# A two-layer decoder trunk with mixture-of-experts stages: how an expert stage's outputs are added, summed and normed at its end

## The edit

- The rows of the first tile still come into Y and are added by VectorE. For tiles 1 to 3 GpSimd issues DMAs from `y_rows` straight onto X with an add (`accum_op`), the second block of a tile behind its first; GpSimd's own adds are gone.
- Sums for tile 0 are made and signalled in halves of 512 columns; VectorE adds and takes statistics half by half. In layer 0 the last step of its norm, the transposes and the waits of `v_tile` go by halves too.
- In layer 1, for tiles 1 to 3, TensorE adds X itself to the sums in PSUM (identity times X), and VectorE takes statistics and the first step of the norm from PSUM. The last tile's last step and its store go in two halves.
- In layer 0 the sums of tiles 1 and 2 come ahead of the mixer; that of tile 3 lies in tile 0 of the mixer. PSUM banks and the order of VectorE's work are new.
- TensorE's branch over the overflow code lies behind tile 0's sums, with a hint placed ahead of the last experts.

```diff
@@ -485,18 +484,19 @@
         TRB = (2, 0)
-        TRF = (2, 6, 2, 6)
-        SB = ((2, 4, 2, 6), (2, 4, 0, 6))
+        TRF = (2, 4, 0, 0)
+        SB = ((2, 4, 0, 2), (2, 4, 0, 6))
         LGB = (4, 2)
         IDA = (7, 3)
         IDR = (3, 7)
         NA = 3
 
         V_PARTS = (slice(0, 4), slice(4, NC))
-        VB = ((0, 4, 2, 0), (6, 4, 2, 6))
+        VB = ((6, 4, 6, 2), (0, 4, 6, 2))
 
         STORED = E - 2
-        FIRST_SUMS = ((0, 1), (0, 1, 2, 3))
+        SUMS = (NT + 1, 2 * NT)
+        NORMS = 2 * NT + 1
         LAG = 3
...
@@ -689,7 +689,8 @@
                     if turn == 1:
-                        dve.wait_ge(o.again, 1)
+                        nc.vector.memset(scr[layer]["gsum"][:, 0:1], 0.0).then_inc(o.again, 1)
+                        dve.wait_ge(o.again, 2)
 
...
@@ -758,26 +759,31 @@
...
-                        for t in FIRST_SUMS[layer]:
-                            ins = sum_of(layer, t)
-                        ins.then_inc(o.again, 1)
-
-            from_turn(1)
...
+            rounds, done = f"over{layer}_rounds", f"over{layer}_done"
+            pe.br_lt(pe.to_reg(load), T + 1, on_true=done, on_false=rounds).branch_hint(soon)
+            with nc.body(rounds, valid_engines=[pe.engine]):
+                round_of(1)
+                pe.wait_ge(o.again, 1)
+                for h in range(2):
+                    ins = sum_half(layer, 0, h)
+                ins.then_inc(o.again, 1)
+                pe.br(done)
+            nc.switch_bb(done)
 
...
@@ -846,14 +852,8 @@
                 wait_rows_out(sp, layer)
-                early = [(0, 0), (1, 0), (0, 1), (1, 1)] if layer == 0 else [(0, t) for t in range(NT)]
-                for k, t in early:
-                    load(k, t)
-                sp.wait_ge(lo_ready, LO[MOE[layer] + E * EU - 1])
-                for t in range(NT):
-                    for k in range(2):
-                        if (k, t) not in early:
-                            load(k, t)
+                for k in range(2):
+                    load(k, 0)
 
...
@@ -943,11 +943,14 @@
                     turn(e)
-                for t in (2, 3):
+                wait_rows_out(pool, layer)
+                for t in range(1, NT):
+                    pool.dma_start(X[:, t, :], y_rows[layer][t * P:(t + 1) * P, :], accum_op=ALU.add) \
+                        .then_inc(first_in[t], 16)
+                for t in range(1, NT):
                     pool.wait_ge(first_in[t], 16 * (layer + 1))
-                    chain.step(nc.gpsimd.tensor_tensor(X[:, t, :], X[:, t, :], Y[layer][0][t][:, :], ALU.add))
-                    pool.wait_ge(second_in[t], 16 * (layer + 1))
-                    nc.gpsimd.tensor_tensor(X[:, t, :], X[:, t, :], Y[layer][1][t][:, :], ALU.add).then_inc(rows_added, 1)
+                    pool.dma_start(X[:, t, :], y_rows[layer][S + t * P:S + (t + 1) * P, :], accum_op=ALU.add) \
+                        .then_inc(second_in[t], 16)
 
...
@@ -1153,16 +1156,20 @@
                     act.wait_ge(normed_p, t + 1)
-                else:
-                    act.wait_ge(normed, 4 + t + 1 if layer == 0 else 8 + 4 + 1)
-                if layer == 1:
                     act.dma_start(out[t * P:(t + 1) * P, :], X[:, t, :]).then_inc(out_done, 16)
                     return
-                act.dma_start(x_mid[t * P:(t + 1) * P, :], X[:, t, :]).then_inc(xmid_out, 16)
+                if layer == 1:
+                    for h in range(2):
+                        act.wait_ge(normed, NORMS + NT + h + 1)
+                        act.dma_start(out[t * P:(t + 1) * P, h * BANK:(h + 1) * BANK], X[:, t, h * BANK:(h + 1) * BANK]) \
+                           .then_inc(out_done, 16)
+                    return
                 for h in range(2):
                     act.wait_ge(tr_ready, TR_FFN + 2 * t + h + 1)
                     copy(xT_hi[:, 4 * h:4 * h + 4, t * P:(t + 1) * P],
                          ps[:, TRF[t] + h, :].rearrange("p (k s) -> p k s", k=4)).then_inc(xt_hi, 1)
+                act.wait_ge(normed, NT + 2 + t)
+                act.dma_start(x_mid[t * P:(t + 1) * P, :], X[:, t, :]).then_inc(xmid_out, 16)
 
...
@@ -1178,13 +1185,14 @@
                 preload(ACT.Sqrt)
+                if layer == 0:
+                    split_hi(act, V0 + 2)
                 root(8 * layer + 4, 0)
                 def scale(t):
                     act.wait_ge(rooted, t + 1)
                     nc.scalar.activation(X[:, t, :], X[:, t, :], ACT.Copy, scale=rstd[:, t:t + 1]).then_inc(scaled, 1)
 
                 if layer == 0:
-                    split_hi(act, V0 + 2)
                     split_hi(act, V0 + 3)
...
@@ -1328,23 +1336,31 @@
                     chain.post(nc.vector.bn_stats(stats[:, h, :], X[:, t, h * BANK:(h + 1) * BANK]))
+                mean_var(q, t)
+
+            def mean_var(q, t):
+
                 chain.sync()
                 nc.vector.bn_aggr(mv[:, t, :], stats[:, :, :].rearrange("p a b -> p (a b)")).then_inc(var_ready, 1)
                 dve.wait_ge(var_ready, q + 1)
 
-            def norm(q, t, par, n_par, last_step=True):
+            def norm(q, t, par, n_par, last_step=True, src=None, parts=1):
 
                 dve.wait_ge(par_in, 32 * n_par)
-                chain.step(nc.vector.scalar_tensor_tensor(out=X[:, t, :], in0=X[:, t, :], scalar=mv[:, t, 0:1],
-                                                          in1=par[:, 0, :], op0=ALU.subtract, op1=ALU.mult))
+                chain.step(nc.vector.scalar_tensor_tensor(out=X[:, t, :], in0=X[:, t, :] if src is None else src,
+                                                          scalar=mv[:, t, 0:1], in1=par[:, 0, :],
+                                                          op0=ALU.subtract, op1=ALU.mult))
                 dve.wait_ge(std_ready, q + 1)
                 ins = nc.vector.reciprocal(rstd[:, t:t + 1], std[:, t:t + 1])
                 if not last_step:
                     ins.then_inc(rooted, 1)
                     return
                 chain.step(ins)
-                nc.vector.scalar_tensor_tensor(out=X[:, t, :], in0=X[:, t, :], scalar=rstd[:, t:t + 1],
-                                               in1=par[:, 1, :], op0=ALU.mult, op1=ALU.add).then_inc(normed, 1)
+                n = D // parts
+                for c in range(parts):
+                    cols = slice(c * n, (c + 1) * n)
+                    nc.vector.scalar_tensor_tensor(out=X[:, t, cols], in0=X[:, t, cols], scalar=rstd[:, t:t + 1],
+                                                   in1=par[:, 1, cols], op0=ALU.mult, op1=ALU.add).then_inc(normed, 1)
 
...
@@ -1515,14 +1531,13 @@
                     add_rows(layer, 0, 0)
-                    add_rows(layer, *((0, 1) if layer == 0 else (1, 0)))
+                    add_rows(layer, 0, 1)
                     y_lo(1, slice(0, D), ps[0:T, 2:4, :].rearrange("p b n -> p (b n)"))
-                    add_rows(layer, *((1, 0) if layer == 0 else (0, 1)))
-                    y_lo(2, slice(0, BANK), ps[0:T, 6, :])
-                    add_rows(layer, 1, 1)
-                    y_lo(3, slice(BANK, D), ps[0:T, 7, :])
                     if layer == 0:
                         own_lo(V0)
+                        own_lo(V0 + 1)
+                    y_lo(2, slice(0, BANK), ps[0:T, 6, :])
+                    y_lo(3, slice(BANK, D), ps[0:T, 7, :])
 
...
@@ -1557,43 +1572,60 @@
 
-                def first(t):
-                    if t >= 2:
-                        dve.wait_ge(rows_added, 2 * layer + t - 1)
-                    dve.wait_ge(sum_ready, NT * layer + t + 1)
-                    nc.vector.tensor_tensor(X[:, t, :], X[:, t, :],
-                                            ps[:, SB[layer][t]:SB[layer][t] + 2, :].rearrange("p b n -> p (b n)"), ALU.add) \
-                             .then_inc(sum_taken, 1)
-                    dve.wait_ge(sum_taken, NT * layer + t + 1)
-                    moments(8 * layer + 4 + t, t)
-
-                def second(t):
-                    norm(8 * layer + 4 + t, t, ffn_par[layer], 2 + 2 * layer, last_step=layer == 0 or t == NT - 1)
-
-
-                first(0)
+                def summed(t):
+
+                    return ps[:, SB[layer][t]:SB[layer][t] + 2, :].rearrange("p b n -> p (b n)")
+
+                def first_tile():
+                    for h in range(2):
+                        cols = slice(h * BANK, (h + 1) * BANK)
+                        dve.wait_ge(sum_ready, SUMS[0] * layer + h + 1)
+                        ins = nc.vector.tensor_tensor(X[:, 0, cols], X[:, 0, cols], ps[:, SB[layer][0] + h, :], ALU.add)
+                        if h == 0:
+                            chain.step(ins)
+                        else:
+                            ins.then_inc(sum_taken, 1)
+                            dve.wait_ge(sum_taken, NT * layer + 1)
+                        chain.post(nc.vector.bn_stats(stats[:, h, :], X[:, 0, cols]))
+                    mean_var(8 * layer + 4, 0)
+
```

(169 more changed lines are left out.)

## The computation

```python
D_MODEL, SEQ, DEPTH, N_EXPERTS, TOP_K, EXPERT_FF = 1024, 512, 2, 16, 2, 512
DEEPNORM_ALPHA = (2 * DEPTH) ** 0.25
...
def grouped_moe(x, router_w, router_bias, w_gate, w_up, w_down):
    ...                                  # gates: two experts of one group for each token
    y = jnp.zeros_like(xt)
    for e in range(N_EXPERTS):
        h = jax.nn.silu(xt @ w_gate[e]) * (xt @ w_up[e])
        y = y + gates[:, e:e + 1] * (h @ w_down[e])
    return y.reshape(bn, s, d)

def reference(x, ...):
    for i in range(DEPTH):
        m = short_conv_mixer(x, ...) if i % 2 == 0 else chunked_sgu_mixer(x, ...)
        x = layer_norm(DEEPNORM_ALPHA * x + m, ln_mix_g[i], ln_mix_b[i])
        f = grouped_moe(x, router_w, router_bias, w_gate[i], w_up[i], w_down[i])
        x = layer_norm(DEEPNORM_ALPHA * x + f, ln_ffn_g[i], ln_ffn_b[i])
    return x
```

## The kernel as it stood

| | |
|---|---|
| median of 3 runs | 1156.58 us (1154.93 to 1156.61) |
| the profiled execution: its own time, span | 1155.39 us, 1153.7 us |
| busy: PE, DVE, ACT, POOL | 1099.0, 852.3, 664.8, 100.1 us |
| chain of waits, shares of the span | PE 91%, DVE 7%, ACT 1%, issue 1% |
| mean granted clock of TensorE | 0.983 |

### Its profile

The page is one execution under the profiler, slowest core; times in us unless marked ns, Lnnn a source line. Parts: engine busy times, 40 slices in busy tenths (PEclk is TensorE's granted clock), DMA queues, the critical chain, the costliest instruction groups (busy, mean ns, idle before and its releaser), DMA issues.

```text
span 1153.7 us, 15350 instructions
## 1 busy us (share of the span) xinstructions
PE 1099.0 (95%) x5422; PEld 869.9 (75%) x5422; DVE 852.3 (74%) x1026; ACT 664.8 (58%) x761; POOL 100.1 (9%) x100
## 2 busy tenths in 40 slices
PE   6999999899999999979999999999989999999992
PEld 5888888577777777757887888888757777777771
DVE  4554556699999998998516445536779999999998
ACT  3322333578888888843417332213548888888862
POOL 2000000111111111040000000000101111111024
PEclk9999999999999999989999999999999999999996
DMA  8925422599999999975304222430489999999971
GB/s 334 380 81 212 145 92 84 208 365 398 380 378 394 376 381 388 375 277 211 126 39 159 97 73 73 160 133 37 149 317 383 396 379 383 392 377 384 389 280 75
DMA packets 51611, 296.01 MB, mean 257 GB/s; under 512 B 8916, under 2 KB 9076, under 8 KB 21984
## 3 DMA queue, kind: packets, MB, share of 16 engines
q1 hardware_dynamic: 36960, 255.87, 57.5%
q10 hardware_dynamic: 6992, 23.71, 5.4%
q0 software_dynamic: 7600, 15.67, 4.0%
HBM read 277.07 MB, written 29.62 MB: 266 GB/s over the span
## 4 chain that ended last, share of the span: by engine, by line
PE 91%; DVE 7%; ACT 1%; issue 1%; DMA 0%; SPq 0%; DVEq 0%; ACTq 0%
PE ps L482 27%; PE ps L484 27%; PE ps L483 27%; PE ps L1884 2%; DVE hot L518 1%; PE ps L2089 1%; PE ps L1790 1%; PE ps L1967 1%; DVE lo L478 1%; PE ps L1907 1%; PE ps L1808 1%; DVE X L1466 1%; PE ps L1779 1%; DVE X L1338 1%; DVE stats L1330 1%
## 5 line engine op out<-in xcount | busy, mean ns | idle before, releaser
L478 DVE TENSOR_TENSOR lo<-raw,hi 128x1024 fp32r<-128x1024 f32 x320 | 379.7, 1224 | 90.7 <-ACT hi L467 89.4
L467 ACT ACTIVATE hi<-raw 128x1024 fp32r<-128x1024 f32 x320 | 332.1, 1058 | 132.2 <-PE ps L484 98.4
L482 PE MATMUL ps<-hi,xgT_hi 128*112 128x512 f32 x480 | 190.0, 396 | 0.0
L484 PE MATMUL ps<-hi,xgT_lo 128*112 128x512 f32 x480 | 188.6, 393 | 0.0
L483 PE MATMUL ps<-lo,xgT_hi 128*112 128x512 f32 x480 | 187.3, 390 | 0.0
L478 DVE TENSOR_TENSOR lo<-raw_more,hi 128x1024 fp32r<-128x1024 f32 x128 | 155.1, 1221 | 14.9 <-ACT hi L467 5.9
L467 ACT ACTIVATE hi<-raw_more 128x1024 fp32r<-128x1024 f32 x128 | 134.7, 1058 | 33.2 <-PE ps L484 24.5
L482 PE MATMUL ps<-xT_hi,hi 128*128 128x512 f32 x320 | 127.4, 398 | 10.5 <-DVE lo L478 8.9
L483 PE MATMUL ps<-xT_lo,hi 128*128 128x512 f32 x320 | 125.3, 392 | 0.0
L484 PE MATMUL ps<-xT_hi,lo 128*128 128x512 f32 x320 | 125.2, 391 | 0.0
L484 PEld LDWEIGHTS ps<-hi,xgT_lo 128*112 128x112 f32 x480 | 83.8, 174 | 26.3
(11 more groups left out here) (203 smaller groups left out, 1461.5 us busy)
## 6 DMA issues: line engine op xcount, KB each, us to landing
raw<-in_w_moe SPq DMA_DIRECT2D x128, 1024.0 KB, 11.3
raw_more<-in_w_moe SPq DMA_DIRECT2D x64, 1024.0 KB, 11.5
raw<-in_w_dense SPq DMA_DIRECT2D x39, 1024.0 KB, 5.3
y_rows<-X ACTq DMA_DIRECT2D x4, 2048.0 KB, 27.1
Y<-y_rows SPq DMA_DIRECT2D x16, 512.0 KB, 5.9
x_rows<-X ACTq DMA_DIRECT2D x8, 512.0 KB, 2.6
xT_raw<-in_x_t SPq DMA_DIRECT2D x4, 512.0 KB, 6.4
X<-in_x SPq DMA_DIRECT2D x1, 2048.0 KB, 9.8
```

The source lines that it names most:

```text
L467: nc.scalar.activation(hi[:, s, :], flat(raw_units(n)), ACT.Copy).then_inc(hi_ready, 1)
L478: eng.tensor_tensor(lo[:, s, :], flat(raw_units(n)), hi[:, s, :], ALU.subtract).then_inc(lo_ready, 1)
L482: nc.tensor.matmul(out_, a_hi, b_hi, start=first, stop=False)
L484: return nc.tensor.matmul(out_, a_lo, b_hi, start=False, stop=last)
```

## Timing with the edit

Change in run time: -1.0%.

| | before | after |
|---|---|---|
| median | 1156.59 us (1154.93 to 1157.0, 4 runs) | 1145.16 us (1141.59 to 1147.11, 4 runs) |
| ratio | | 0.9895 (95% interval 0.9877 to 0.9914) |
| profiled execution: time, span | 1155.39, 1153.7 us | 1144.45, 1142.8 us |
| busy PE, DVE, ACT, POOL | 1099.0, 852.3, 664.8, 100.1 us | 1105.0, 836.7, 663.3, 89.7 us |
| mean granted clock | 0.983 | 0.993 |

The kernel became 11.4 us faster, where 16 were forecast. The last silu (an activation of ScalarE) of each expert stage is a fixed point ahead of the change: all later events can be counted from it (494.30 and 1113.19 us before, 494.63 and 1106.11 us after).

A forecast was written before the change was run, and what follows sets the result against it. TensorE was taken to carry the chain of waits except at the layers' ends, VectorE alone setting layer 1's. Wins of 8, 1 and 8 us gave 1156.6 - 17 = 1139.6, with lost overlap 1140.5 us, range 1136 to 1147.

The forecast's parts named there:

- layer 0's end: Where TensorE idled for VectorE's norm of tile 0 before the mixer: 8 us to be won.
- layer 1's end: Stretch that VectorE alone sets: its end moves from 1149.6 to about 1141.8; with the halved store, 8 us won.
- slow adding DMAs: Strongest way to slower: adding DMAs at 20 us each, not 4.8, stall both layers, about 1168 us; slower has chance 0.04.
- Mixer's start: Layer 0: VectorE finishes tile 0 sooner, so the mixer starts at about 514.6 instead of 521.21.
- The loss behind it: Layer 0, behind the mixer's start: VectorE's tight order gives back 1 to 3 us in waits for splits and tile 1's norm.
- Two sums off TensorE's path: Layer 0: two sums leave TensorE's path, worth 3.7 us.
- The mixer's later wait for V: A wait later in the mixer, where 1 us was to be won.
- Layer 1's statistics of tile 0: Layer 1's end: one add fewer (1.1 us) and halves bring these statistics to about 1129, not 1130.8.
- Layer 1's tiles: Layer 1's end: each later tile takes VectorE about 3.1 us instead of 4.88; TensorE keeps up at 2.7 us.
- The last step: Layer 1's end: VectorE's last step of 3.27 us should shrink to about 2.
- The store: Layer 1's end: the store in halves, counted within that end's 8 us without a size of its own.

## Review

### Why the time fell by 11 us and not by 17

The forecast was 1140.5 us (1136 to 1147); 1145.16 us was measured. The direction and the range held, the sum of 17 us was half as large again as the 11.4 us measured.

**Main cause.** VectorE got through tile 0 sooner behind layer 0's experts, where TensorE had stood 8.12 us for it, and through each tile sooner behind layer 1's, where it had set the end. Of the 10.9 us by which the profiled span shrank, 6.5 lie at layer 0's end, 0.9 in the mixer, 3.8 at layer 1's end; 0.3 were lost ahead of both.

At layer 0's end the mixer's first matmul comes 6.6 us earlier. GpSimd no longer adds beside VectorE: with four such adds put back the mixer starts 3.7 us later. Tile 0 goes by halves: with tile 0 whole it starts 1.9 to 2.2 us later. If the two add up, which was not tried, they make 5.6 to 5.9 of the 6.6 us. A third thing was not tried by itself: a split of a weight unit, 2.62 us beside GpSimd's add and 1.22 us alone, stood between the last low part and tile 0's add and now lies ahead of the low parts. Its own 1.2 us can hold the rest.

These pieces are read at the mixer's start, which is 20.27 or 20.28 us after the last silu in all four profiles with this code up to there, so 1.9 and 3.7 us are clear of chance. In the time of the whole kernel neither is clear of the spread: 1145.94 us with GpSimd's adds put back and 1143.79 us with tile 0 whole, one run each, against 1141.59 to 1147.11 us.

At layer 1's end tile 0's statistics come 1.85 us earlier, with an add of 2.65 us gone from VectorE's way ahead of the last low part. Each later tile then takes VectorE 3.58 us instead of 4.88. Adding X in PSUM on TensorE brings 0.64 of that: with VectorE's add put back a tile takes 4.22 us and VectorE ends 2.3 us later. The other 0.66 us are the norm's first step: 1.95 us before, when it ran beside GpSimd's bias add, and 1.28 us after, when the trace has the two apart.

**What all of it hangs on: the hint.** The forecast left at nothing TensorE's branch over the overflow code, which the change moved from behind the early sums to between tile 0's sums and the next. The change gives the branch a hint, placed ahead of the last expert's work. Without the hint the engine stood still for 5.5 and 3.5 us in layer 0 and 5.7 us in layer 1, and the kernel took 1161.02 us, slower than the one before. In the kernel before, no matmul of layer 0 waited behind the branch except those that had 8.12 us to wait for VectorE anyway, and in layer 1 none came behind it. As a way to "slower" this was the strong one; the forecast had named slow adding DMAs.

**Mixer's start (forecast 6.6 us earlier): right.** It came 20.28 us after the stage's last silu instead of 26.91. **The loss behind it (forecast 1 to 3 us, for tight order on VectorE): the size held by luck.** TensorE did lose 1.2 us to a late split, but because VectorE had waited 2.73 us for tile 1's rows; with the rows copied by plain DMAs, and so in time, the same order of work made TensorE wait for no split.

**Two sums off TensorE's path (3.7 us): wrong count.** Before, the sums of tiles 2 and 3 lay between the mixer's matmuls; after, that of tile 3 still does. Eight matmuls at 0.23 us, 1.8 us, left the path. From the mixer's start to the transposes of tile 2 the kernel takes 22.89 us, before 22.77: the 1.8 us won went into the 1.2 us of the late split and into gaps around the transposes. (The first mixer matmuls were granted 0.53 in the profile before and 0.54 in the one after.) So 6.5 us instead of 8. The mixer's later wait for V (1.6 us) is gone, and the stretch to layer 1's last silu is 0.9 us shorter, as forecast (1); in the profiles of the edited kernels it is 0.4 to 1.8 us shorter, so the size is not sharp.

**Layer 1's statistics of tile 0 (1.8 us earlier): right,** 1.85. But the halves have no part in the end: with tile 0 whole VectorE ended no later (30.41 us after the last silu both ways, with rows copied by plain DMAs).

**Layer 1's tiles (forecast 3.1 us each): 3.58.** The forecast took TensorE to keep up at 2.7 us a tile. It read four trace records in 1.88 us as four float32 matmuls; each such matmul is two records, so one costs 0.86 us and a tile 3.58 us of TensorE, more than VectorE's 2.95 (its pace where it didn't wait). In front of that TensorE waited 1.02 us for tile 1's rows. Both together put the last statistics 1.6 us behind the forecast; with plain copies, so with rows in time, 0.3 us of that is left, for TensorE can then start early. With the last step below, this is the term that missed most: 8 us were forecast for layer 1's end and 3.8 came.

**The last step (forecast about 2 us): 3.44.** GpSimd's bias add for tile 2 runs beside it. Without that add it took 1.42 us. The forecast let the step shrink, but the partner that runs beside it had not moved away.

**The store (forecast a little shorter): 0.9 us longer,** 5.01 instead of 4.12 us behind VectorE. ScalarE issues the store of tile 2 at GpSimd's end, just ahead of the two halves; without the bias add the tail was 4.59 us. What holds the rest was not tried.

**Adding DMAs.** The forecast's sum had no term for late rows; it named slow adding DMAs only as the way to "slower", at 20 us each. An adding transfer keeps the DMA engines full at 211 GB/s where a plain one moves 398, so that two in a row took 16.3 us in layer 1 and 26.2 us in layer 0, beside the stream of weights. With plain copies in their place (tiles 1 to 3 then lack ALPHA*x and the first block's rows) the kernel took 1140.25 us, 4.9 less. In the profiles the rows account for 1.3 us of it at layer 1's end and 1.2 us at layer 0's. Another 1.6 us at layer 0's end are TensorE's clock: the mixer's first matmuls were granted 0.54 in the profile of the changed kernel and 1.00 in that with plain copies, behind the same waits. Whether the adding has a part in that was not tried.

The same two things show in the spread. Three profiles with layer 0's code unchanged have the transposes of tile 2 at 42.5, 43.2 and 46.2 us after the last silu. Tile 1's rows were complete at 24.0, 24.7 and 25.3 us, TensorE waited 1.92, 0.97 and 3.20 us for the split, and the lower clock cost the matmuls around it nothing, about 1.6 and about 2.5 us. Whether this makes up the 5.5 us over which the changed kernel's runs spread was not tried.

### What to carry to other kernels

Price an instruction-side event as you price data: when a branch moves into a stretch where its engine has work, look in the trace for gaps behind it. Without the hint TensorE stood still for 9.0 us in layer 0 and 5.7 us in layer 1 here, with it no such gap was left (1161.0 us against 1145.2 us for the kernel). Before taking a bound for an engine from the trace, count how many records one instruction of the program makes (two for a float32 matmul here, so 0.86 us and not 0.43). Ask of each helper that stays which of VectorE's two-operand steps it runs beside: moving adds from GpSimd to DMAs freed VectorE, while the bias add of tile 2, which stayed, cost 2.0 us on the last step. And before a stage's gain is put down to an edit, look whether the two profiles had the same granted clock there: 1.6 of 2.8 us were the clock's here.

### What the runs showed of the hardware

- TensorE without a hint: 5.48 and 3.49 us of "issue" behind a branch in layer 0, 5.68 us in layer 1; with a hint placed ahead of the last expert's work, none.
- Adding DMAs from DRAM to SBUF: 211 GB/s against 398 GB/s plain, both at a full share of the DMA engines; a 512 KB transfer of layer 1 landed in 8.2 us against 5.8 (medians of six).
- A float32 matmul of 128x512 takes two records, 0.86 us together; float32r ones follow each other by 0.23 us at a granted clock of 1.00.
- TensorE's waits of 2.12 and 1.50 us, close together, came before a granted clock of 0.79 in the 16 us from 20 us after the last silu on; with two waits of about 0.8 us in their place it was 1.00 in two kernels (rows copied plainly; no bias add for tile 2) and 0.89 and 0.79 in two others (the changed kernel; VectorE adding the sums in layer 1, where a third wait of 3.20 us came ahead of the drop), so the same order of work doesn't fix the clock.
